# Divided waits in the mLSTM layers, and the last mixer's gates as VectorE dot products

## The edit

Three things are changed. The eight gate tiles of layer 3 (phase 1) are no longer multiplied by TensorE: they are streamed transposed, as `ada_column` tiles, four in the down projection of layer 1 and four in that of layer 2, behind weight tiles 2, 4, 6 and 8. VectorE makes dot products of their rows with the two conditions, in steps 2 to 9 of the projection, two at each step; the conditions are brought to all partitions by way of a small tensor in memory. A column tile's buffer is released when its four dot products are done. The remaining modulation tiles keep their order, so that the fills among the heads of layer 3 and one ahead of its gates fall away, with the transposes of that phase. The wait for all queries and keys is divided: the products of three heads wait for all but the last group, the fourth head for the last. The wait ahead of each half of the values is divided by sample.

```diff
-CONV_FILL = {0: 3, 3: 3}
+CONV_FILL = {0: 3, 3: 2}
-HEAD_FILL = {0: [2, 3, 3, 2], 3: [2, 2, 2, 1]}
+HEAD_FILL = {0: [2, 3, 3, 2], 3: [0, 0, 0, 0]}
+COLUMN_LAYER = 3
+COLUMN_AT = [2, 4, 6, 8]
...
-    adas = iter([("ada", i, g) for i in range(DEPTH) for g in range(ADA_TILES)])
+    adas = iter([("ada", i, g) for i in range(DEPTH) for g in range(ADA_TILES)
+                 if (i, g // ADA_PHASE) != (COLUMN_LAYER, 1)])
...
-        order += [("ffn_down", i, t) for t in range(11)]
+        for t in range(11):
+            order.append(("ffn_down", i, t))
+            if i in (1, 2) and t in COLUMN_AT:
+                order.append(("ada_column", COLUMN_LAYER, 4 * (i - 1) + COLUMN_AT.index(t)))
...
                 if last[0] == "ada":
                     sp.wait_ge(S["ada_used"], INDEX[last] + 1)
+                elif last[0] == "ada_column":
+                    sp.wait_ge(S["dot_done"], 4 * INDEX[last] + 4)
...
-                    if t == 3 and i:
-                        mod_rows(i, 1)
-
-                pe.wait_ge(S["qk_sum"], 16 * (j + 1))
+
                 for b in range(2):
                     for hs in range(4 * b, 4 * b + 4):
                         h, s = hs // 2, hs % 2
+                        if hs in (0, 6):
+                            pe.wait_ge(S["qk_sum"], 16 * j + (14, 16)[hs // 6])
...
                 for half in range(2):
-                    if half == 0:
-                        pe.wait_ge(S["st_evac"], 4 * (j + 1))
-                    else:
+                    def free(s):
+                        if half == 0:
+                            pe.wait_ge(S["st_evac"], 4 * j + 2 * s + 2)
+                        else:
+                            pe.wait_ge(S[("v_evac_a", "v_evac_d")[s]], 4 * j + 2)
+
+                    if half:
                         fill(V_FILL)
-                        pe.wait_ge(S["v_evac_a"], 4 * j + 2)
-                        pe.wait_ge(S["v_evac_d"], 4 * j + 2)
...
+                    if j == 6 and i in (1, 2):
+                        act.wait_ge(S["condr_kept"], 16)
+                        act.dma_start(cond_all[:, :], cond_out.rearrange("a b -> (a b)").unsqueeze(0)
+                                      .to_broadcast([P, NS * D])).then_inc(S["conda_landed"], 16)
...
+            def dot(g, n):
+
+                r = POS["ada_column", COLUMN_LAYER, g]
+                landed(dve, r)
+                dve.wait_ge(S["conda_landed"], 16 * (g // 4 + 1))
+                for s in range(NS):
+                    o, done = (n * KD + g) * NS + s, 4 * g + 2 * n + s
+                    if done:
+                        dve.wait_ge(S["dot_done"], done)
+                    dve.scalar_tensor_tensor(product[:, :], raw[r % RAW][:, n * D:(n + 1) * D], 1.0,
+                                             cond_all[:, s * D:(s + 1) * D], ALU.mult, ALU.mult,
+                                             accum_out=dots[:, o:o + 1]).then_inc(S["dot_done"], 1)
...
-            def project(n0, count, nk, r, begin=0, columns=None):
+            def project(n0, count, nk, r, begin=0, columns=None, dots_of=None):
 
                 for t in range(begin, count):
                     split_lo(dve, n0 + t + 1)
                     if t == begin and columns is not None:
                         columns()
+                    if dots_of is not None and 2 <= t <= 9:
+                        dot(4 * dots_of + (t - 2) // 2, t % 2)
                     for pair in ends_pair(nk, t):
                         pair_used(dve, n0, nk, pair)
                         residual(r, pair)
...
-                if i:
-                    copy_mod(i, 1)
...
                     if g == 2 and i:
-                        mod_columns(i, 1)
+                        dve.wait_ge(S["dot_done"], 32)
+                        for n, coef in enumerate(coef_g):
+                            link(dve.tensor_tensor(v3(coef[:, :], NS), v3(dots[:, n * KD * NS:(n + 1) * KD * NS], NS),
+                                                   sc("ada_c", n * KD, KD).unsqueeze(2).to_broadcast([P, KD, NS]), ALU.add))
...
-                project(INDEX["ffn_down", i, 0], 11, 2 * NJ, 2 * i + 1, 1)
+                project(INDEX["ffn_down", i, 0], 11, 2 * NJ, 2 * i + 1, 1,
+                        dots_of=i - 1 if i in (1, 2) else None)
```

More of the change, by code:

```diff
@@ L62 @@
           ("ml_conv_w", 2 * 3 * KI), ("ml_conv_b", 2 * KI), ("ml_norm_w", 2 * KI), ("ml_skip", 2 * KI),
-          ("n0", 2 * 16), ("m0", 2), ("b_gate", 2), ("sink", NH), ("final_w", KD), ("cond", 2 * KD)]
+          ("n0", 2 * 16), ("m0", 2), ("b_gate", 2), ("sink", NH), ("final_w", KD), ("cond", 2 * KD), ("ada_c", 2 * KD)]
 COL = {}
@@ L150, with mod_index @@
 ADAS = [tile for tile in ORDER if tile[0] == "ada"]
-MAIN = [tile for tile in ORDER if tile[0] != "ada"]
-INDEX = {tile: n for tiles in (MAIN, ADAS) for n, tile in enumerate(tiles)}
+COLUMNS = [tile for tile in ORDER if tile[0] == "ada_column"]
+MAIN = [tile for tile in ORDER if tile[0] not in ("ada", "ada_column")]
+INDEX = {tile: n for tiles in (MAIN, ADAS, COLUMNS) for n, tile in enumerate(tiles)}
+def mod_index(i, phase):
+    return 3 * i + phase - ((i, phase) > (COLUMN_LAYER, 1))
 def chunked(w, k0, nk, c0, nc):
@@ L191, in host_tile @@
         return np.concatenate([rows[:, v * D:(v + 1) * D] for v in MOD_SOURCE[2 * p:2 * p + 2]], 1)
+    if kind == "ada_column":
+        o = P * tile[2]
+        return np.concatenate([w["ada_w"][i][:, v * D + o:v * D + o + P].T for v in MOD_SOURCE[2:4]], 1)
     if kind == "ml_x":
@@ L266, in host_arrays @@
     put("cond", np.stack([columns(w["c_ctx"]), columns(w["c"][0])], 2).reshape(P, 2 * KD))
+    put("ada_c", np.concatenate([columns(w["ada_b"][COLUMN_LAYER].reshape(6, D)[v]) for v in MOD_SOURCE[2:4]], 1))
     ada_b = np.zeros((DEPTH, 4, 32, 3, ADA_N), f)
@@ L274, in host_arrays @@
         "stream": stream, "small": small,
+        "cond_rows": np.concatenate([w["c_ctx"].reshape(-1), w["c"][0].reshape(-1)]).reshape(16, P).astype(f),
         "x": np.concatenate([w["x_prompt"][0], w["x_sample"][0]], 0).T.reshape(KD, P, TOK).transpose(1, 0, 2)
@@ L339, in build @@
     ow = [sb(f"ow{b}", 2 * TOK, F32, rW + 4 * KB + 2 * KB * b) for b in range(2)]
+    cond_all = sb("cond_all", NS * D, F32, rB + 12 * KB)
+    product = sb("product", D, F32, rB + 20 * KB)
+    cond_out = nc.dram_tensor("cond_out", (16, P), F32, kind="Internal").ap()
     RB = sb("RB", 2 * TOK, F32, rW)
@@ L388, in build @@
     ccol = small_sb("ccol", NS * 36)
+    dots = small_sb("dots", 2 * KD * NS)
+    cond_row = small_sb("cond_row", P, rows=16)
     gI, gF, gA, gM, gb, gc, gG = (small_sb(n, TOK) for n in ("gI", "gF", "gA", "gM", "gb", "gc", "gG"))
@@ L427, in build @@
     names = """raw0 raw1 raw2 raw3 hi_done lo_done half_used
-        loads x_loaded cond_silu cond_zero cond_done ada_used misc_init
+        loads x_loaded cond_silu cond_zero cond_done ada_used dot_done condr_landed condr_silu condr_kept conda_landed misc_init
         adab_landed modb_done modT_mm modT_done
@@ L592, in wide_up, with rows_stationary @@
                     mm.then_inc(S["half_used"], 1)
-            def rows_stationary(n, chunk, first, last):
+            def rows_stationary(n, chunk, first, last, free=None):
                 for h in range(2):
@@ L599, in rows_stationary @@
                     for s in range(NS):
+                        if first and h == 0:
+                            free(s)
                         a_hi, a_lo = chunk(h, s)
@@ L678, in ada @@
                 r = POS["ada", i, g]
-                if k == 0 and 3 * i + phase:
-                    pe.wait_ge(S["modT_done"], 3 * i + phase)
+                if k == 0 and i + phase:
+                    pe.wait_ge(S["modT_done"], mod_index(i, phase))
                 landed(pe, r)
@@ L695, in mod_rows @@
             def mod_rows(i, phase):
-                pe.wait_ge(S["modb_done"], 3 * i + phase + 1)
+                pe.wait_ge(S["modb_done"], mod_index(i, phase) + 1)
                 for b in range(4):
@@ L809, in mlstm @@
                         rows_stationary(n0 + 8 * half + t, lambda k, s: both(A_hi, A_lo)(2 * t + k, s),
-                                        t == 0, t == 7)
+                                        t == 0, t == 7, free)
                         if step == 1:
@@ L1643, in _ @@
             copy(v3(cond_wide[:, :], ADA_M)[:, :, 0:NS], v3(cond[:, :], NS), "cond_done")
+            act.dma_start(cond_row[:, :], io["cond_rows"]).then_inc(S["condr_landed"], 16)
+            act.wait_ge(S["condr_landed"], 16)
+            act.activation(cond_row[:, :], cond_row[:, :], ACT.Silu).then_inc(S["condr_silu"], 1)
+            act.wait_ge(S["condr_silu"], 1)
+            act.dma_start(cond_out, cond_row[:, :]).then_inc(S["condr_kept"], 16)
             for k, name in enumerate(("z_silu",)):
@@ L1657, in _ @@
                 if i + 1 < DEPTH:
-                    act.wait_ge(S["modb_done"], 3 * i + 3)
+                    act.wait_ge(S["modb_done"], mod_index(i, 2) + 1)
```

(4 more changed lines are left out.)

## What the kernel has to compute

```python
sc = jax.nn.silu(c_ctx)
sl = jax.nn.silu(c)
for i in range(DEPTH):
    kind, j = i % N_MIXERS, i // N_MIXERS
    mod_c = (sc @ ada_w[i] + ada_b[i]).reshape(6, D_MODEL)
    mod_l = (sl @ ada_w[i] + ada_b[i]).reshape(Bd, 6, 1, D_MODEL)
    hc = _rmsnorm(xc, norm_w[i, 0]) * (1.0 + mod_c[1]) + mod_c[0]
    ...
    if kind == 0:
        oc, Cf, nf, mf = _mlstm_mixer(hc, C0, n0, m0, ml_w_up[j], ...)
    ...
    xc = xc + mod_c[2] * oc
    xl = xl + mod_l[:, 2] * ol
    hc = _rmsnorm(xc, norm_w[i, 1]) * (1.0 + mod_c[4]) + mod_c[3]
    hl = _rmsnorm(xl, norm_w[i, 1]) * (1.0 + mod_l[:, 4]) + mod_l[:, 3]
    xc = xc + mod_c[5] * _conv_ffn(hc, ffn_w_up[i], ffn_conv_w[i], ffn_conv_b[i], ffn_w_down[i])
    xl = xl + mod_l[:, 5] * _conv_ffn(hl, ffn_w_up[i], ffn_conv_w[i], ffn_conv_b[i], ffn_w_down[i])
```

## Baseline

| what | value |
|---|---|
| median of three runs | 1865.88 us (1864.75 to 1870.98) |
| profiled execution, its own time | 1867.3 us |
| its span | 1865.5 us |
| PE busy | 1806.4 us, 97% |
| DVE busy | 1340.8 us, 72% |
| ACT busy | 981.5 us, 53% |
| mean DMA rate | 224 GB/s |

### Profiler output for the unedited kernel

How to read it: one execution, slowest core, us unless ns; L and a number is a source line. 1 busy time by engine, 2 the same in 40 slices (tenths; PEclk the granted TensorE clock), 3 DMA queues, 4 the chain that set the end, 5 groups by cost and what they waited for, 6 DMA issues and landing times.

```text
span 1865.5 us, 27382 instructions
## 1 busy us (share of the span) xinstructions
PE 1806.4 (97%) x11100; PEld 1499.6 (80%) x11100; DVE 1340.8 (72%) x1973; ACT 981.5 (53%) x1470; POOL 178.8 (10%) x154
## 2 busy tenths in 40 slices
PE   5999999999999989999999999999999999999998
PEld 2988777797888867888977678888888786878888
DVE  2865677668897566998655688966764776769984
ACT  1754344545674354766344466744653445447763
POOL 2100121001000113000011110002100210020001
PEclk8999999999999999999999999999999999999999
DMA  8565656867655757665574776556555647645542
GB/s 350 207 226 194 201 206 226 316 229 285 248 181 191 276 207 291 248 243 185 197 297 166 295 279 261 188 184 249 226 183 185 231 175 282 242 159 203 189 177 87
DMA packets 72527, 418.12 MB, mean 224 GB/s; under 512 B 12176, under 2 KB 18696, under 8 KB 24144
## 3 DMA queue, kind: packets, MB, share of 16 engines
q1 hardware_dynamic: 54288, 392.98, 56.4%
q10 hardware_dynamic: 18112, 23.38, 3.9%
HBM read 405.35 MB, written 10.95 MB: 223 GB/s over the span
## 4 chain that ended last, share of the span: by engine, by line
PE 87%; DVE 6%; DMA 2%; ACT 2%; issue 2%; POOL 1%; POOLq 0%; SPq 0%; DVEq 0%; ACTq 0%
PE ps L586 18%; PE ps L606 9%; PE ps L641 9%; PE ps L589 9%; PE ps L568 6%; PE ps L622 5%; PE ps L644 4%; PE ps L571 3%; PE ps L683 3%; PE ps L554 3%; PE ps L556 3%; PE ps L555 3%; DMA raw<-in_stream 2%; DVE spl_lo L471 2%; PE ps L890 1%
## 5 line engine op out<-in xcount | busy, mean ns | idle before, releaser
L471 DVE TENSOR_TENSOR spl_lo<-raw,spl_hi 128x1024 fp32r<-128x1024 f32 x556 | 686.9, 1258 | 189.0 <-ACT spl_hi L460 188.2
L460 ACT ACTIVATE spl_hi<-raw 128x1024 fp32r<-128x1024 f32 x556 | 574.2, 1053 | 301.0 <-PE ps L644 111.0
L586 PE MATMUL ps<-H,spl_hi 128*128 128x512 f32 x1408 | 443.9, 397 | 3.6 <-DVE H L1756 3.6
L589 PEld LDWEIGHTS ps<-H,spl_lo 128*128 128x128 f32 x1408 | 264.5, 188 | 62.4
L589 PE MATMUL ps<-H,spl_lo 128*128 128x256 f32 x1408 | 276.7, 278 | 0.0
L586 PEld LDWEIGHTS ps<-H,spl_hi 128*128 128x128 f32 x1408 | 214.3, 189 | 14.9 <-issue 14.8
L641 PE MATMUL ps<-G,spl_hi 128*128 128x512 f32 x528 | 165.8, 395 | 0.0
L568 PE MATMUL ps<-B,spl_hi 128*128 128x512 f32 x512 | 160.9, 395 | 0.0
L554 PE MATMUL ps<-H,spl_hi 128*128 128x256 f32 x512 | 147.9, 289 | 6.7 <-DVE H L1756 5.2
L556 PE MATMUL ps<-H,spl_lo 128*128 128x256 f32 x512 | 145.9, 285 | 0.0
L555 PE MATMUL ps<-H,spl_hi 128*128 128x256 f32 x512 | 145.9, 285 | 0.0
(11 more groups left out here) (248 smaller groups left out, 2894.9 us busy)
## 6 DMA issues: line engine op xcount, KB each, us to landing
raw<-in_stream SPq DMA_DIRECT2D x374, 1024.0 KB, 4.9
out_new_C<-c_stage ACTq DMA_DIRECT2D x16, 512.0 KB, 6.2
ada_b<-in_ada_b ACTq DMA_DIRECT2D x4, 768.0 KB, 9.4
E<-rows_out ACTq DMA_DIRECT2D x8, 256.0 KB, 4.3
Em<-rows_out ACTq DMA_DIRECT2D x8, 256.0 KB, 4.6
x<-in_x ACTq DMA_DIRECT2D x1, 1024.0 KB, 12.0
wide<-rows_out ACTq DMA_DIRECT2D x8, 128.0 KB, 4.7
cache<-in_na_cache ACTq DMA_DIRECT2D x1, 1024.0 KB, 8.3
```

The lines of the kernel that those rows point to most:

```text
L460: act.activation(spl_hi[m % SPL][:, :], raw[r % RAW][:, h * HALF:(h + 1) * HALF], ACT.Copy).then_inc(S["hi_done"], 1)
L471: dve.tensor_tensor(spl_lo[m % SPL][:, :], raw[r % RAW][:, h * HALF:(h + 1) * HALF], spl_hi[m % SPL][:, :].bitcast(F32), ALU.subtract).the ...
L586: pe.matmul(banks[:, b * 512:(b + 1) * 512], spl_hi[m % SPL][:, c], H[:, kk * 512:(kk + 1) * 512], start=kk == 0, stop=False, skip_group_c ...
L589: mm = pe.matmul(banks[:, b * 512:b * 512 + TOK], spl_lo[m % SPL][:, c], H[:, kk * 512:kk * 512 + TOK], start=False, stop=kk == KD - 1, sk ...
```

## Measured

Slower: a run takes 1.9% more time than it did.

| kernel | median us | ratio to the kernel before, 95% interval |
|---|---|---|
| before | 1866.61 | |
| the change | 1902.11 | 1.0189 (1.0176 to 1.0201) |

The change makes the kernel 35.5 us slower. The profiled execution has a span of 1903.0 us against 1865.5 us.

The account below looks back on a forecast made before the run. TensorE, busy for 97% of the span, was taken to set the pace. From 1866 us, 12 us of savings came off and 31 us of ring stalls were added: 1885 us, range 1868 to 1896.

Parts of the forecast that it names:

- the ring of four load buffers: Down projections of layers 1 and 2: column tiles keep buffers through two steps of dots, delaying weight tiles; about 31 us lost.
- The savings: Work and waits taken off TensorE's path, by moving layer 3's modulation tiles and dividing waits: some 12 us saved in all.
- the divided waits: Hide 2.5 us before the state products, most of 1.7 us before the values, perhaps 1 us between their halves.
- the gate tiles with their transposes: Layer 3: eight tiles leaving TensorE save about 7.5 us, one perhaps lost again; four small transposes save under 1 us.
- The first stall: Down projection, weight tile 5: ready near 902.2 while TensorE wants it near 898.4, a stall of 3.8 us.
- The stalls of a projection: After the first 3.8 us, later column tiles lose 4.7 us twice, plus some 2.5 us at the end; two projections about 31 us.
- some 2.5 us at the end: Last loss counted in each down projection, after the two losses of 4.7 us; the forecast names no wait for it.

## Afterwards

### Why the prediction had the mechanism but fell short of the time

The change was forecast to cost 19 us (1885 us, at most 1896); it cost 35.5 us. The main cause is the ring of four load buffers: a column tile keeps its buffer until VectorE has done its dots of two successive steps, so the weight tile that is to follow into this buffer is issued too late. With the column tiles in buffers of their own, and the same dots at the same steps, the kernel took 1860.27 us instead of 1902.11 us, 41.8 us less. With the column tiles still in the ring but their four dots done at one step it took 1874.60 us. The forecast named this mechanism; the step that failed is that it followed the ring only to the end of a projection, and that it priced a stall by its length.

- *The savings* were forecast at 12 us. Read in the profiled executions between the starts of the norms, they were 10.5 us: 2.5 us up to the inner norm of layer 0, 8.0 us in layer 3. The kernel before with the divided waits alone (1862.50 us instead of 1866.26 us) takes 2.6 us less in layer 3. So the divided waits account for some 5 us in the two layers, as forecast, and the gate tiles with their transposes for some 5.4 us, where about 7 us of the forecast sum were theirs. In that layer TensorE waits 1.0 us longer for the sums of the modulation tiles than before, and 0.6 us for a tile of the heads (`A`) for which it had not waited.
- *The first stall* was forecast at 3.8 us, with the dots' end near 895.1 and the tile ready near 902.2. The trace has 893.9 and a wait of 3.74 us that ends at 901.09. A dot of 1,024 columns took 1.22 us at the median, for an estimate of 1.3 us.
- *The stalls of a projection* were forecast at 3.8, 4.7 and 4.7 us and "some 2.5 us at the end", 31 us for two projections. The waits were 3.74, 2.52, 4.65 and 0.21 us in layer 1, 11.1 us in all, so the waiting was overstated. But the two projections grew by 16.6 and 17.8 us, 34.4 us together. What was left out is TensorE's clock: behind two of the three long stalls of layer 1 the granted clock fell to half (1.2 GHz) for a while, a stretch that began at the end of the wait at 901.2 had a mean of 0.61, and the same matmuls kept TensorE busy for 49.3 us instead of 45.1 us. The last 1.3 us are VectorE's: it was still splitting when TensorE was done, and started the last residual that much later.
- *The hand-over to the next stage* is where the forecast missed most. No term of it follows the last column tile out of the projection; even if the 2.5 us "at the end", for which it names no wait, were meant for this, they are half of what it cost. This tile's buffer is released by the dots of step 9, the last that has any, and its next tile is no weight tile but a modulation tile that TensorE multiplies ahead of the next norm, on the critical path. The load was issued near 945.8, the projection's matmuls had ended by 946.6, and TensorE then waited 4.05 us for it. From the last residual to the norm's variance it took 7.43 and 7.52 us instead of 2.50 us: 9.9 us in two layers. With the four dots at one step this buffer came free 11.7 us ahead of the last residual instead of 2.3 us, and the stretch took 2.50 us as before the change in both layers, which shows the cause.
- *What was not followed to the end*: these misses (1.5, 3.4 and 9.9 us) and the 3.7 us of growth in other stretches make 18.5 us in the profiled executions, whose spans lie 37.5 us apart; the medians lie 35.5 us apart, 16.5 us more than forecast. Of the 3.7 us, 1.35 us lie in the stage behind the first hand-over, which began at half clock (950 to 960 us); with the column tiles in buffers of their own and with the four dots at one step, where that wait is absent, the same stage took as long as before, within 0.4 us. Another 1.4 us lie in the mixer of layer 1, and the kernel with the divided waits alone shows them too (106.4 us against 105.0 us), so the column tiles are not their cause; what is stays open.

Here is that hand-over, after the change, on TensorE, and then the busy times from 950 to 960 us with the granted clock (the third value from the end, 0.50):

```profile
950.68 1.94 PE L709 MATMUL ps<-raw,cond_wide 128*32 128x512 f32 x8 [4.05 <-DMA raw<-in_stream]
952.54 1.01 PE L742 MATMUL ps<-small,sqa 128*128 128x1 f32 x4
953.42 1.84 PE L747 MATMUL ps<-small,sq 128*128 128x1 f32 x8
```

```profile
950.00:960.00 10.00, 9.32 (x44) 4.42 (x48) 1.44 (x3) 0.00 (x0) 1.62 (x2) 0.50 1.02 424
```

The same modulation tile of eight records took 1.07 us before the change:

```profile
932.20 1.07 PE L683 MATMUL ps<-raw,cond_wide 128*32 128x512 f32 x8
```

So the stall costs twice: 4.05 us of waiting, and then slower work, because the clock is at half when TensorE starts again. The Trainium skill, in the page "TensorE: Matmul & The Clock Gate", Part 1, says that the array falls back to 1.2 GHz when it has been idle and gets 2.4 GHz back once it has been busy. The trace agrees: a granted clock of 0.50 behind the wait, and 1.94 us against 1.07 us for one tile.

### What to carry to other kernels

A tile in a shared ring of load buffers costs as long as it is held, not only as long as it is read: work that is off the critical path must not keep a slot that the critical stream needs next. Count the loop (release, transfer, splits, next release) against the time in which the consumer finishes the tiles between, and follow the last slot into the next stage, where it may hold up another tile. When late work needs a tile of its own, give it buffers outside the ring; here that turned 35.5 us lost into 6.0 us won, with the same operations on the same engines and only the loads issued from ScalarE instead of SyncE. Price a stall above its length: here the work behind it ran at half clock for a while.

### What the runs showed of the hardware

A stall of TensorE was followed by work at half clock in several places, and its length alone did not decide it. With the change, the stretch from 901.2 to 905.0 us behind a wait of 3.74 us had a mean granted clock of 0.61, while the one from 916.6 to 920.4 us behind a wait of 2.52 us was at 1.00. With the four dots at one step, a wait of 2.22 us was followed by a stretch at 0.61 (the row by itself; the third value from the end is the clock):

```profile
916.60:920.40 3.80, 3.80 (x21) 3.33 (x22) 3.77 (x4) 2.12 (x3) 2.00 (x1) 1.00 0.45 192
901.20:905.00 3.80, 3.80 (x14) 3.22 (x15) 3.77 (x6) 2.01 (x2) 0.00 (x0) 0.61 0.48 201
```

```profile
915.62:920.00 4.38, 4.38 (x20) 4.05 (x21) 1.08 (x1) 0.62 (x1) 0.00 (x0) 0.61 0.86 346
```

The forecast had priced stalls by their length only.

Two of the 32 dots of 1,024 columns, one in each projection, took 2.3 us instead of 1.22 us, while GpSimd was adding squares; this is the first:

```profile
916.83 2.00 POOL L2392 TENSOR_TENSOR sqa<-sq,sq 128x512 f32<-128x512 f32 x1 [172.14 <-ACT sq L1236]
917.59 2.32 DVE L1818 SCALAR_TENSOR_TENSOR product<-raw,cond_all 128x1024 f32<-128x1024 f32 x1
```

From 917.59 to the end of GpSimd's addition at 918.83 it is 1.24 us, and the dot took 1.10 us longer. With the four dots at one step it was another dot that met the addition, and it took 2.33 us. The Trainium skill, in "SBUF — State Buffer", Terms, says that VectorE and GpSimd share a pair of ports, that one operation holds it to its end, and that the other is blocked; the two rows agree with this, though no run was made to test it.
